# Norm sums by two bf16 matmuls, later stores of converted weight rows, and a row-wise front with four w_in blocks

**Trace summary.** The page is one execution under the profiler, slowest core; times in us unless marked ns, Lnnn a source line. Parts: engine busy times, 40 slices in busy tenths (PEclk is TensorE's granted clock), DMA queues, the critical chain, the costliest instruction groups (busy, mean ns, idle before and its releaser), DMA issues.

```text
span 803.8 us, 16258 instructions; the slowest of 8 cores (795.6 to 803.8 us)
## 1 busy us (share of the span) xinstructions
PE 782.8 (97%) x4896; PEld 474.5 (59%) x4896; DVE 597.2 (74%) x1046; ACT 446.0 (55%) x1001; POOL 328.9 (41%) x311
## 2 busy tenths in 40 slices
PE   7999999999999999999999979999999999999996
PEld 5445445555555555555545535577765777579973
DVE  3897448797886776578999668776689657886677
ACT  3433284675665644586674434664448534765473
POOL 5542001004001134579634322496546583494422
PEclk9999999999999999999999989999999999999999
DMA  9999803936215989999973995684533855277773
GB/s 181 202 162 156 165 2 97 212 105 158 85 41 89 212 153 175 171 152 145 189 179 101 182 264 161 181 188 144 171 108 63 206 179 184 58 137 231 222 230 144
DMA packets 88772, 124.35 MB, mean 155 GB/s; under 512 B 13136, under 2 KB 69072, under 8 KB 88672
## 3 DMA queue, kind: packets, MB, share of 16 engines
q0 software_dynamic: 38992, 43.14, 37.5%
q1 hardware_dynamic: 49696, 80.18, 32.3%
HBM read 117.40 MB, written 36.24 MB: 191 GB/s over the span
## 4 chain that ended last, share of the span: by engine, by line
PE 78%; DMA 7%; DVE 5%; issue 5%; ACT 3%; POOL 1%; DVEq 0%; SPq 0%; ACTq 0%; POOLq 0%
PE ps L558 78%; DMA big<-xT 4%; DMA w_dns<-big 2%; DVE big L934 2%; DMA big<-w_dn 1%; POOL big L571 1%; ACT big L930 1%; DVE big L493 0%; DVE big L645 0%; ACT L616 0%; POOL big L944 0%; DVE big L1064 0%; ACT big L616 0%; ACT big L943 0%; DVE big L813 0%
## 5 line engine op out<-in xcount | busy, mean ns | idle before, releaser
L558 PE MATMUL ps<-big 128*128 128x392 bf16 (+10 forms) x4878 | 782.0, 323 | 15.9 <-ACT ps L924 4.9
L558 PEld LDWEIGHTS ps<-big 128*128 128x128 bf16 x4878 | 471.1, 98 | 322.0 <-issue 28.0
L934 DVE SCALAR_TENSOR_TENSOR big<-ps,big 128x448 f32<-128x448 f32 (+2 forms) x440 | 252.6, 635 | 80.9 <-ACT big L927 62.5
L944 POOL TENSOR_TENSOR big<-big 128x448 bf16<-128x448 f32 (+2 forms) x110 | 125.2, 1153 | 164.9 <-ACT big L943 105.9
L930 ACT ACTIVATE big<-ps,big 128x448 f32<-128x448 f32 (+2 forms) x220 | 127.1, 601 | 17.5 <-PE ps L558 8.7
L943 ACT ACTIVATE big<-big 128x448 f32<-128x448 f32 (+2 forms) x110 | 59.9, 545 | 68.5 <-DVE big L934 66.4
L981 POOL TENSOR_TENSOR big<-big 128x896 bf16<-128x896 bf16 (+3 forms) x45 | 84.5, 1887 | 18.0 <-PE ps L558 17.0
L796 ACT ACTIVATE big<-ps 128x392 f32<-128x392 f32 (+1 forms) x80 | 39.3, 513 | 58.3 <-DVE big L815 29.0
L569 POOL DMA_DIRECT2D big<-xT x16 | 14.9, 957 | 132.5 <-DVE big L856 119.4
L571 POOL DMA_DIRECT2D big<-w_up x44 | 32.0, 747 | 52.8 <-PE ps L558 48.1
L924 ACT ACTIVATE ps<-big 128x4 f32<-128x4 f32 (+1 forms) x98 | 17.1, 174 | 60.4 <-PE ps L558 59.5
(11 more groups left out here) (86 smaller groups left out, 458.7 us busy)
## 6 DMA issues: line engine op xcount, KB each, us to landing
big<-w_dns SPq DMA_DIRECT2D x30, 704.0 KB, 5.3
big<-w_up POOLq DMA_DIRECT2D x44, 256.0 KB, 15.1
big<-w_dnb SPq DMA_DIRECT2D x16, 704.0 KB, 4.6
big<-w_in POOLq DMA_DIRECT2D x32, 256.0 KB, 21.9
big<-xT POOLq DMA_DIRECT2D x16, 392.0 KB, 7.7
big<-w_dn POOLq DMA_DIRECT2D x8, 704.0 KB, 12.7
w_dnb<-big SPq DMA_DIRECT2D x8, 704.0 KB, 7.4
big<-xT SPq DMA_DIRECT2D x6, 784.0 KB, 5.9
```

Of the source, the lines that this page charges most:

```text
L558: ins = e.matmul(o, lhsT=l, rhs=x, start=(start and i == 0), stop=(stop and i == last))
L934: dve(lambda e, b=b, fj=fj, tt=tt, k=k: e.scalar_tensor_tensor(out=tt[:, 0:n], in0=ps[:, b * 512 + k:b * 512 + k + n], scalar=cc(C_WF + 44 ...
L944: prod[0] = S.add("pool", lambda e: e.tensor_tensor(out=gb.ap[:, q, 0:n], in0=g, in1=v, op=ALU.mult), [T.t()], [("sb", gb.off + q * gb.cw, ...
```

**Timings so far.**

| what | value |
|---|---|
| time, median of 3 runs | 807.01 us (806.89 to 808.33) |
| the profiled execution: its own time, its span | 805.84 us, 803.8 us |
| spans of the 8 cores | 795.6 to 803.8 us |
| TensorE busy, VectorE, ScalarE, GpSimd | 782.8 us (97%), 597.2, 446.0, 328.9 us |
| granted TensorE clock, 440 to 480 us and 480 to 520 us | 0.91 and 1.00 |
| DMA busy share of the slice 422 to 442 us | 0.3 |
| first matmul with w_in starts | 14.72 us |
| a norm sum: f32r matmul start, next matmul start | 37.43 us, 37.75 us |
| VectorE's last addition before a norm sum (L607) | 18 times, median 568 ns |
| wait of TensorE at L924, core 7 | 1.9 us |

**Task.**

```python
def trunk_layer(x, ...):
    h = rmsnorm(x, g_pre_mix)
    u, v, bg, cg, ga, gb = split(h @ w_in)                    # 1024 -> 4*512 + 2*1024
    a = multiscale_pool(u, ...)                               # windows 2, 4, 8, 16, then w_pool
    cv = causal_dwconv(cg * v, buf_conv, w_conv)              # depthwise, 3 taps
    b = (bg * cv) @ w_conv_out
    x = x + rmsnorm((sigmoid(ga) * a + sigmoid(gb) * b) @ w_o, g_post_mix)
    h = rmsnorm(x, g_pre_ffn)
    upc = causal_dwconv(h @ w_up, buf_ffn, w_ffn_conv)        # 1024 -> 2*2816, 3 taps
    gate, val = split(upc)
    x = x + rmsnorm((silu(gate) * val) @ w_down, g_post_ffn)  # 2816 -> 1024
```

**Patch.** It has five parts. (1) The last VectorE addition before each norm sum is gone; TensorE sums the two bf16 chunks with two matmuls. (2) The store of a converted w_down row to w_dnb is no longer issued with its load, but at the start of the second FFN tile for the first four rows and behind their products for the other four. (3) In the front, x of the first tile lies row block by row block in DRAM, four w_in blocks are multiplied with it as its parts arrive (one before), the loads of the first four no longer wait for x, seven blocks per tile are taken before the norm is applied (five before), and the order of the blocks differs. (4) The sample columns of the last FFN tile are worked on in two parts, the first at pair 18, and the epilogue of the tile before moves behind the second. (5) In the last product the factor 1/D moves into the activation that squares.

```diff
-FSEQ = (("v", 0), ("c", 0), ("v", 1), ("c", 1), ("u", 0), ("b", 0), ("v", 2), ("c", 2),
+FSEQ = (("v", 0), ("c", 0), ("v", 1), ("c", 1), ("u", 0), ("v", 2), ("c", 2), ("b", 0),
         ("b", 1), ("v", 3), ("c", 3), ("b", 2), ("u", 1), ("b", 3), ("u", 2), ("u", 3))
-NRAW = 5
-M0, M1 = 8, 12
+NRAW = (7, 7)
+M0, M1 = 9, 12
...
     def wdn_load(s):
         m, buf = ROWS[s], W_DN[s % NW]
         wload(buf, w_dn[m:m + 1], 0, after=[last_pe[0]])
-        sp_dma(w_dnb[m], buf.flat, [buf.t()], [("wdb", m)], 128 * FC * 128 * 2)
+
+    def wdn_store(s):
+        m, buf = ROWS[s], W_DN[s % NW]
+        sp_dma(w_dnb[m], buf.flat, [buf.t()], [("wdb", m)], 128 * FC * 128 * 2, after=[last_pe[0]])
...
-        dve(lambda e: e.tensor_tensor(out=frow(sq)[:, 0:n], in0=sq.ap[:, 0, 0:n], in1=sq.ap[:, 1, 0:n], op=ALU.add),
-            [sq.t(0, 2)], ["frow"], n, pri=pri)
 
     def sums(sq, n, lo=0, flt=2500.0):
-        pe([(bank(SB, n, lo), ONESR, frow(sq)[:, lo:n])], ["onesr", "frow"], [("ps", SB)], n - lo, flt=flt)
+        pe([(bank(SB, n, lo), ONES, sq.ap[:, r, lo:n]) for r in range(2)], [ONESB.t(), sq.t(0, 2)], [("ps", SB)], n - lo, flt=flt)
...
         pe([(bank(b, N), wb[:, JORD[k], :], gb.ap[:, k, 0:N]) for k in range(FC)], [wt.t(), gb.t()], [("ps", b)], N)
+        if s >= NW:
+            wdn_store(s)
         if s + NW < 8:
             wdn_load(s + NW)
...
     for i in range(16):
-        wload(W_IN, w_in, i, after=[xs0[1 if i else 0]])
+        wload(W_IN, w_in, i, after=[xs0[0 if i < 6 else 1]] if i > 3 else [])
...
-    for k, m in PARTS0:
-        if k == 6:
-            win_group(0, 0, b0, F_lo(0, 0), RAW[0], 0, 6)
+    for i, (k, m) in enumerate(PARTS0):
         pe([(bank(SB, N0), ONES, XSQ2[0].ap[:, r, :]) for r in range(k, k + m)], [ONESB.t(), XSQ2[0].t(k, m)],
            [("ps", SB)], N0, start=k == 0, stop=k == 7)
-        if k < 4:
-            warm(20)
+        if i < 2:
+            warm(16)
+        for g, (a, z) in {1: [(0, (0, 4))], 2: [(0, (4, 6)), (1, (0, 6))], 3: [(0, (6, 7)), (1, (6, 7)), (2, (0, 7))],
+                          4: [(g, (7, 8)) for g in range(3)] + [(3, (0, 8))]}.get(i, []):
+            win_group(0, g, b0[g], F_lo(0, g), RAW[0], a, z)
     ln_exp(0, N0, sq=1)
-    win_group(0, 0, b0, F_lo(0, 0), RAW[0], 6, 8)
...
             if t == 1 and j in (0, 2):
+                for s in (j, j + 1):
+                    wdn_store(s)
                 wsum(j // 2)
...
+            if t == NTB - 1 and j == 18:
+                sample_cols(0, 9)
...
-    sample_cols()
+    sample_cols(9, FH, -100e3)
+    epi_y(NTB - 2)
```

More of the change, by code:

```diff
@@ L7 @@
 BF16 = mybir.dt.bfloat16
-F32R = mybir.dt.float32r
 AF = mybir.ActivationFunctionType
@@ L293, in dout @@
         return nc.dram_tensor(name, list(shape), F32, kind="ExternalOutput").ap()
-    xT = [din("xT%d" % t, [4, 128, 2 * TA[t]]) for t in range(NTA)]
+    xT = [din("xT%d" % t, [4, 128, 2 * TA[t]] if t else [8, 128, TA[t]]) for t in range(NTA)]
     w_in = din("w_in", [32, 128, KC * 128])
@@ L322, in build_nc @@
     big = stack.enter_context(nc.sbuf_tensor("big", [128, SBW], F32))
-    f32r = stack.enter_context(nc.sbuf_tensor("f32r", [128, 128 + NMX], F32R))
     ps = stack.enter_context(nc.psum_tensor("ps", [128, 4096], F32))
@@ L361, in build_nc @@
     SD = com(3, NMX)
-    ONESR, FROW = f32r[:, 0:128], f32r[:, 128:128 + NMX]
     W0 = com.o
@@ L597, in build_nc, with tree @@
     assert h2b.end <= HSB.off
[L599 to L603, removed]
+    def tree(sq, n):
+        for w in (4, 2):
             dve(lambda e, w=w: e.tensor_tensor(out=sq.ap[:, 0:w, 0:n], in0=sq.ap[:, 0:w, 0:n], in1=sq.ap[:, w:2 * w, 0:n],
                                                op=ALU.add), [sq.t(0, 2 * w)], [sq.t(0, w)], w * n, rate=2.0)
-            w //= 2
-        dve(lambda e: e.tensor_tensor(out=frow(sq)[:, 0:n], in0=sq.ap[:, 0, 0:n], in1=sq.ap[:, 1, 0:n], op=ALU.add),
-            [sq.t(0, 2)], ["frow"], n, pri=pri)
     def sums(sq, n, lo=0, flt=2500.0):
-        pe([(bank(SB, n, lo), ONESR, frow(sq)[:, lo:n])], ["onesr", "frow"], [("ps", SB)], n - lo, flt=flt)
+        pe([(bank(SB, n, lo), ONES, sq.ap[:, r, lo:n]) for r in range(2)], [ONESB.t(), sq.t(0, 2)], [("ps", SB)], n - lo, flt=flt)
     def ln_exp(i, n, sq=None, lo=0, ps_out=False, pri=0, after=()):
@@ L738, in load_states, with conv_ready @@
                     [ST_POOL.t(c, 1)], [RED.t(c, 1)], NS * w)
+    cv_wait, cv_free = [[] for _ in range(NTA)], [x.n for x in CV]
+    def conv_ready(t):
+        while cv_wait[t] and cv_free[t]:
+            cv_free[t] -= 1
+            conv_c(t, cv_wait[t].pop(0))
     def F_lo(t, i):
@@ L745, in F_block @@
         N, lo = TA[t], F_lo(t, i)
-        raw = t < 2 and i < NRAW
+        raw = t < 2 and i < NRAW[t]
         if b is None:
@@ L760, in F_block @@
             dve(lambda e: e.tensor_tensor(out=pv, in0=src, in1=pv, op=ALU.mult), [("ps", b), P.t(c, 1)], [P.t(c, 1)], N)
-            conv_c(t, c)
+            cv_wait[t].append(c)
+            conv_ready(t)
         elif kind == "u":
@@ L773, in F_block @@
                 [("ps", b), cb.t(s, 1)], [bg.t(c, 1)], N)
+            cv_free[t] += 1
+            conv_ready(t)
     def small_states():
@@ L861, in epi_r @@
         else:
-            xs = xT[t][q].rearrange("p (c n) -> p c n", c=2)[:, :, lo:N]
+            xs = (xT[t][q].rearrange("p (c n) -> p c n", c=2) if t else xT[t][k:k + 2].rearrange("c p n -> p c n"))[:, :, lo:N]
             pool_dma(r, xs, [R[t].t(k, 2)], [R[t].t(k, 2)], 2 * 128 * 2 * N * 4, acc=True)
@@ L945, in pair, with sample_cols @@
               [T.t()], [("sb", gb.off + q * gb.cw, n // 2)], dur=n * 2.17 + 100)
-    def sample_cols():
+    def sample_cols(lo, hi, pri=0):
         t = NTB - 1
         gb, N = G[t % 2], TB_N[t]
[L951 to L962, removed]
@@ new lines, in sample_cols @@
+        four = lambda x, c: x.rearrange("p (h a i c) -> p h a i c", h=2, a=2, c=c)
+        pr = four(PRE.flat, NS)
+        tl = four(TAIL.ap[:, 0, :], 18)
+        w2 = cc(C_WF + 88, 44).rearrange("p (h a i) -> p h a i", h=2, a=2)
+        sm = four(YTOK[1].ap[:, 0, 0:704], NS)
+        n = 2 * (hi - lo) * NS
+        it = [JORD[q] for q in range(2 * lo, 2 * hi)]
+        tok = [("sm", h, lo) for h in range(2)]
+        own = [YTOK[1].t()] if lo == 0 else []
+        for h in range(2):
+            o = sm[:, h, :, lo:hi, :]
+            dve(lambda e, h=h, o=o: e.tensor_tensor(out=o, in0=tl[:, h, :, lo:hi, 2:18],
+                                                    in1=w2[:, h, :, lo:hi].unsqueeze(3).to_broadcast([128, 2, hi - lo, NS]), op=ALU.mult),
+                [("tail", h * FC + j) for j in it] + [KCST], [tok[h]] + (own if h == 0 else []), n, pri=pri)
+            dve(lambda e, h=h, o=o: e.tensor_tensor(out=o, in0=o, in1=pr[:, h, :, lo:hi, :], op=ALU.add), [tok[h], PRE.t()], [tok[h]], n,
+                pri=pri)
+            if h == 0:
+                silu[0] = act(lambda e, o=o: e.activation(out=o, in_=o, func=AF.Silu), [tok[0]], [tok[0]], n, tab="silu", pri=pri)
@@ L964, in gtok @@
+        dve(lambda e: e.tensor_tensor(out=gb.ap.rearrange("p (i a) n -> p a i n", a=2)[:, :, lo:hi, N - NS:N], in0=sm[:, 0, :, lo:hi, :],
+                                      in1=sm[:, 1, :, lo:hi, :], op=ALU.mult),
+            tok + [YTOK[1].t()], [("sb", gb.off + q * gb.cw + (N - NS) // 2, NS // 2) for q in range(2 * lo, 2 * hi)], n, pri=pri)
     def gtok(t, par, half):
@@ L1069, in epi_y @@
         last = t == NTB - 2
-        tree(YSQ, N, 1, pri=-112e3 if last else 0)
         sums(YSQ, N, flt=1000.0 if last else 2500.0)
@@ L1132, in down_last @@
                 act(lambda e, b=b, n=n, sc=sc: e.activation(out=JUNK.ap[:, 0, 0:n], in_=bank(b, n), func=AF.Square,
-                                                            accum_out=col(sc)),
+                                                            scale=D ** -0.5, accum_out=col(sc)),
                     [("ps", b)], [JUNK.t(), ctk(sc)], n, psum=True)
@@ L1140, in down_last @@
                     o = new()
[L1141 to L1147, removed]
+                    dve(lambda e, o=o, sc=sc, p=bias: e.tensor_scalar(out=col(o), in0=col(sc), scalar1=EPS if p is None else col(p),
+                                                                      scalar2=None, op0=ALU.add),
+                        [ctk(sc)] + ([] if bias is None else [ctk(bias)]), [ctk(o)], 1)
                     bias = o
-            l, r = new(), new()
-            act(lambda e, l=l, sc=sc, p=bias: e.activation(out=col(l), in_=col(sc), func=AF.Ln, scale=1.0 / D, bias=col(p)),
+            r = new()
+            l = new()
+            act(lambda e, l=l, sc=sc, p=bias: e.activation(out=col(l), in_=col(sc), func=AF.Ln, bias=col(p)),
                 [ctk(sc), ctk(bias)], [ctk(l)], 1, ap=1, tab="ln")
@@ L1184, in build_nc @@
     for q, (k, m) in enumerate(PARTS0):
```

(43 more changed lines are left out.)

**Estimate beforehand.** TensorE, busy for 97% of the span, was taken as the bound, so only its waits, clock and own work count. The terms 7.7 + 1.3 + 0.5, about 9.5 us, less a little given back, led to 797.5 us, range 793.5 to 802.5.

**Effect.** Change in run time: -0.7%.

The changed kernel takes 802.26 us (median of 5 runs, 800.54 to 803.81) where the kernel before, measured beside it, takes 807.63 us: 0.993 of the time, 95% interval 0.9908 to 0.9953. That is a gain of 5.4 us. The forecast was 797.5 us, a gain of 9.5; the measured time lies just inside the upper end of its range, 793.5 to 802.5. The execution that was profiled is the fastest of the five (800.54 us), so its waits may be shorter than usual. In the experiments some executions fell into a slower state of the chip, in which the cores of one die show a lower granted clock and the kernel takes 850 us and more: the medians count them, the ratios do not, and so a gain is taken from the ratio.

A forecast was written before the change was run, and what follows sets the result against it.

The forecast's parts named there:

- main term: Second FFN tile: TensorE's 4.9 us wait vanishes with the moved row stores; core 3 gains some 7.7 us, clock included.
- How long the queue was held: SyncE's queue, second FFN tile: row's store blocks it for the load's 11.84 us; sums' stores go out about 12 us earlier.
- The wait and the clock: Core 3 after the long wait: granted clock fell for some microseconds; without the wait, 4.9 us and about 3 us gained.
- the cores close up near 795 to 796 us: Ends of the cores: cores 3 and 7, 7.1 us apart, come together near 795 to 796 us without the wait.
- the norm sums were called neutral: Norm sums on TensorE: two bf16 matmuls take about one f32r matmul's time (0.32 us); VectorE loses 18 additions of 0.56 us.
- the wait did not vanish: Second FFN tile: the 4.9 us wait before a pair's first matmul should vanish once the row's store sits behind its product.
- The front: Before the first projection: four blocks begun as rows arrive, weights not held back, give 1 to 2 us, partly paid by later x.
- The end: Last product: sample columns in two parts remove most of a 0.8 us wait; 0.5 us in the sum.
- The feared other side: Moved stores refuse ring buffers and collide with sums' stores, early w_in loads delay x: about 810 us; slower, chance 0.06.
- The place of the first four: Start of the second FFN tile: the slice where the first four stores now fall has DMA engines only 0.3 busy.

**Why the prediction was right in its main term and too high in its sum.**

**What made the kernel faster.** The main cause is the moved stores of the converted w_down rows. With them alone, the kernel took 800.44 us against 805.81 (ratio 0.9936, a gain of 5.2 us), as much as the whole change (0.993); with everything but them, 804.55 (0.9986). Before, such a store stood in SyncE's in-order queue until its row's load had landed, with two stores of weight sums behind it; ScalarE could not evict a product into the buffer that those sums still occupied, and TensorE stood idle for 4.1 to 4.9 us on four of the eight cores. With the stores moved alone, seven cores had no such wait and the eighth 0.6 us. In the company of the other parts the moved stores are worth 4.5 us by the ratios and 2.3 us by the medians. There the row's store delayed the sums' stores by 1.3 us at most, and whether its place in the queue or its 704 KB on the DMA engines did the rest is open.

**How long the queue was held: mis-sized.** The prediction took the whole load of a row, 11.84 us, for the time in which its store blocked the queue, and let the sums' stores go out 12 us earlier. For most of the load SyncE was busy issuing seven small stores of x; the row's store then held the queue for 2.6 to 4.0 us. With it moved alone, the sums' stores went out 3.9 us earlier in their tile and landed 3.6 us earlier. That was enough here, because without the row's store they land just before ScalarE needs the buffer.

**The wait and the clock.** The prediction said that the wait costs more than itself, 4.9 us of idle time and about 3 us of lowered clock, because the granted clock fell behind it. That was right. From the start of the second FFN tile to the half-width matmuls of the fourth, the core with the wait of 4.9 us took 214.2 us, and 206.5 us with the stores moved alone: 7.7 us. In the 40 us around the wait, the clock was 0.91 on the three cores that waited 4.5 to 4.9 us and 0.96 on the one that waited 4.1 us, and 1.00 on the four that waited 1.9 us or less. With everything but the stores, a wait of 7.0 us came with 0.91 again; in the profiled execution of the changed kernel, whose waits there are 2.9 us at most, all eight cores kept 1.00. The length of the wait does not decide it alone: with only the front changed, one core had 0.96 behind a wait of 2.2 us, and another 1.00 behind one of 3.0 us. The Trainium skill, TensorE: Matmul & The Clock Gate, section "HAM oscillation — how this bites in real kernels", tells that a TensorE which waits long enough for data between two bursts starts the next at half its clock. The trace agrees, with weight loads 0.385 us apart behind the wait of 4.9 us and 0.19 us apart once the clock was back.

**Why 7.7 us on a core are 5.2 us of the time.** The time is that of the slowest core. The prediction let the cores close up near 795 to 796 us once the wait was gone. With the stores moved alone they ended between 794.6 and 798.7 us, in the order in which they had begun the FFN (335.5 to 339.5 us): a late front now sets the time.

**The step that failed: the norm sums were called neutral.** The prediction took the f32r matmul for as long as two bf16 ones, because the next matmul started 0.32 us after it. That number left out that the f32r matmul had itself started 0.03 us after its predecessor, where plain matmuls are 0.166 us apart. Counted over its neighbours, it costs 0.19 us, and two bf16 matmuls cost 0.33. The first FFN tile, with two such sums and no waits, shows it: 67.26 us with f32r, 67.54 with bf16. For 18 sums the difference of 0.14 us would be 2.5 us. About half of it is seen as time. The twelve sums ahead of the FFN made it begin 1.3 us later, in the means of the kernels that differ in this part of the code only in their sums. The six in the FFN cost nothing in sum (0.1 us less), since short waits went with the old ones. VectorE was freed of 18 additions of 0.57 us, and these were not always off the path: in one kernel with the old sums a core's TensorE waited 1.0 us for such an addition.

**The second step that failed: the wait did not vanish.** In the changed kernel it is still 0.5 to 2.9 us, 1.8 us in the mean of the cores, against 2.7 before. With the norm sums put back and everything else kept it is gone on six cores and 0.9 us on two. The bf16 sums have no part in this traffic. But every queue's order comes from one list scheduler, and with them it put eleven small stores of x ahead of the two stores of weight sums instead of seven. On the slowest cores of the two kernels these took 13.5 us to issue instead of 7.1, and the stores behind them left at 460.6 instead of 455.4 us. Storing each chunk of x in one transfer, so that three stood there, removed this wait and brought other ones, up to 2.6 us, for VectorE, whose next instruction in order waited for a w_down load or for a buffer that a store of sums still read; the time hardly moved (ratio 0.9922). So the order in the queue is what held the stores back, while how much of the stretch is bound by the DMA engines themselves stays open.

**Together.** With the norm sums put back, the change takes 796.9 us against 805.8, ratio 0.989, a gain of 8.9 us, close to the 9.5 that were forecast. That closeness is in part luck: the wait with its clock was put at 7.7 us and gave 5.2 alone, the front at 1.3 and gave 1.5, the end at 0.5 and gave 1.6. What the bf16 sums cost is 3.5 us by the two gains, with intervals that just overlap (0.9867 to 0.9913 and 0.9908 to 0.9953). The mean spans of the profiled executions (796.6 and 793.4 us) give 3.2 us: 1.5 us until the FFN begins, a term that scatters by up to 1 us between executions, 1.7 us for the wait in its second tile with what follows from it, and nothing in the rest. Over all executions of the two kernels, five and four, the mean spans are 4.0 us apart. About half is thus the price of the matmuls, and half the order of the queue.

**The front.** Forecast was a gain of 1 to 2 us, partly paid for by a later x. Alone it gave 1.5 us (ratio 0.9982, interval 0.9966 to 0.9998). The payment is real too: on the slowest core of the changed kernel the last part of x was squared at 18.25 us instead of 13.72, TensorE waited up to 3.2 us for a part, and that core's clock over the first 20 us was 0.83. A clock below 1.00 in that time was seen on 16 of 40 cores with the new front and 4 of 24 with the old. That core stood 1.2 us behind the mean of the cores when the FFN began, and it had one of the longest waits in the second tile, 2.8 us: both together made it the slowest.

**The end.** Forecast was 0.5 us; the time gave 1.6 (ratio 0.998), and the stages 2.1 us on every core. In the last product, a wait of 0.84 us before the sample columns became 0.23, and the product takes 0.9 us less. The other 1.3 us lie early in the last FFN tile. The kernel before has a wait of TensorE for GpSimd there, 1.1 us, which the prediction had not connected with the new order of the products; it is gone.

**The feared other side** was that the moved stores would hold up the ring buffers and collide with the stores of the sums. Nothing of it showed: with the stores moved alone, seven cores went through the stage in which they fall without a wait, and the stages from the fourth tile on were equal to those before, 90.27 and 69.20 us. The place of the first four was misread all the same. They fall at 409 to 417 us, and in the slice from 402 to 422 us the DMA engines were 0.7 busy before, not 0.3.

**What to carry to other kernels.**

In a queue that runs in order, a transfer that waits for another transfer holds up everything behind it. How long is read from the queue's own waits, not from the length of the other transfer: here a load of 11.84 us held the queue for 3.2. Put a store behind the point at which its source is surely there, and look at what else now stands ahead of the transfer on the critical chain: where a scheduler orders the queues, an unrelated part of the change can move it. The cost of an instruction in a pipelined stream is read over its neighbours, from the start of the one before to the start of the second one behind, never from one distance; best from a whole stage that holds a known number of them.

**What the runs showed of the hardware.**

- An f32r matmul of 392 columns with 128 x 128 weights costs 0.19 us in a stream, a bf16 one 0.166 us. So one f32r matmul is cheaper than two bf16 ones, unless TensorE has to wait for the addition that goes with it. Its start in the record lies 0.03 us behind its predecessor's, so that the single distance behind it (0.32 to 0.34 us) overstates it.
- SyncE issued eleven stores of 32 KB in 128-byte pieces in 13.5 us, while the DMA engines were busy (1.2 us each; 0.4 us each for the first ones of the stretch), and three of 128 KB in 1 KB lines in 4.3 us: about the same bytes (352 and 384 KB) in a third of the time. The Trainium skill, DMA: Bandwidth & Descriptors, section "Specifications", puts the smallest transfer at full rate at 512 B. By that rule the 128-byte pieces run below the full rate. The runs show the time to issue and not the rate, and agree in direction.
- In the first 20 us, with short warming matmuls before and between its waits, TensorE had a lowered clock on 20 of the 64 cores profiled, and more often with the new front (16 of 40), whose longest waits were longer (1.5 to 3.7 us against 1.4 to 2.3).
- A wait of 4.9 us in a stream of matmuls cost 7.7 us in all: the weight loads behind it were 0.385 us apart instead of 0.19 for 5.6 us. Behind waits of 2 to 3 us the granted clock fell on some cores and stayed at 1.00 on others (0.96 in the 40 us around a wait of 2.2 us, 1.00 around one of 3.0).
